# The four weight tiles of mixer B's second group are multiplied with 130 token columns instead of 258

## The chip, the cores and the metric

The kernel runs on the eight cores of one Trainium2 chip. Every core runs the same program on its own data and no core waits for another, so the time of an execution is the time of its slowest core, in device microseconds (us). Lower is better.

## The reference, cut to what matters

One inference step of a decoder layer: a prompt of 512 tokens and eight decode tokens, model width 1024. A normalized input is multiplied with one large combined weight; the results feed two attention mixers, whose gated outputs are projected back.

```
h = RMSNorm_pre(x)
[qA kA vA fA zA | qB kB vB zB | gA gB] = h @ w_in
A: forgetting attention, 8 heads x 64
B: dilated causal attention, 3 head groups x 4 heads x 64,
   (window, dilation) = (128,1), (512,4), (2048,16)
x = x + RMSNorm_post((sigmoid(gA)*u_A + sigmoid(gB)*u_B) @ w_out)
x = x + sigmoid(x @ w_ple_gate) * RMSNorm_ple(p @ w_ple)
```

What matters here is kB and vB of mixer B's second group (dilation 4): 256 channels of keys and 256 of values.

## The kernel before, in words

**Tokens.** A core owns the 64 prompt tokens of one residue modulo 8, and one decode token. It holds all 512 prompt tokens as channels by tokens in h_hi and h_lo, `NT` = 514 columns: 2 lead-in columns for the decode token, its own 64 tokens, then the other residues. The residues are ordered so that the one that differs by 4 comes right behind its own. With dilation 4 the second group of mixer B only ever looks at these two residues, which are the first `NEAR` = 2 + 64 + 64 = 130 columns. Its keys kN and values vN are buffers of 130 columns.

**Products.** Each fp32 operand is split into a high part (ScalarE, `hi_part`, L941) and a low part (VectorE, `lo_part`, L1120), both of type fp32r, and a product is three matmuls, hi\*hi, hi\*lo and lo\*hi (`product`, L586). A matmul brings its own weight load (LDWEIGHTS) with it.

**Tiles.** The weights come in tiles of 128 by 1024 values, in the order of the list `SCHED`. For a narrow tile (names KA, VA, KB, VB, KN, VN with a number) the weights are the stationary operand, 128 columns wide, and the tokens are the moving one: eight chunks of the model width by three matmuls make 24 matmuls for each half of the tokens, and each half accumulates in a PSUM bank of its own. The halves are 258 and 256 columns. The tiles KN0, KN1, VN0, VN1 are those of the second group; each has one job (one bank), so only the first half is multiplied: 24 matmuls with 258 moving columns. For a wide tile the 66 own tokens are stationary and 512 weight columns move.

```
LEAD_IN = 2
OWN = LEAD_IN + MINE
NEAR = OWN + MINE
HALVES = ((0, NT // 2 + 1), (NT // 2 + 1, NT))
...
         "KB1", "oA3", "later", "VB1", "KO", "KN0", "KN1", "tKO", "vtB", "VN0", "VN1", "sB0", "vtN", "G1", "pB0", "sB1", "srow", "G2", "oB0",
```

**Around the tiles.** Each engine walks through `SCHED` in order. On TensorE KN0 and KN1 follow the wide tiles of KO; then come transposes (tKO at L751, vtB at L763), then VN0 and VN1, then the scores of mixer B (sB0: L785 for the first group, L787 for kN, L788 for the third), a transpose of vN (vtN, L859) and the wide tiles of G1. VectorE takes the result of each narrow tile out of PSUM (`narrow_out`, L1358). For the second group it reads 130 columns only, so the other 128 that were multiplied are used by nobody. Between these it computes the low parts of coming tiles; a high part may be written once TensorE has finished the tile that held the slot (4 slots, 6 from VN1 on), and the weight loads from memory (SP's queue, L429) run ahead over 9 raw slots from KO on. After sB0 VectorE forms the row maxima (L1244 on), ScalarE the exponentials (L1012), VectorE divides (L1261) and TensorE transposes (L795).

Of the kernel before, what the change touches and what calls it, by code (L numbers as in the profile page):

```python
# [57 lines left out]
NEAR = OWN + MINE  # L58
# [162 lines left out]
def build(nc, A, O):  # L221
    with ExitStack() as ctx:
# [339 lines left out]
        def _(pe):  # L562
            mm = nc.tensor.matmul

            def open_job(job):
                k = JOB[job]
                if k >= NPJ:
                    pe.wait_ge(s_free[k % NPJ], k // NPJ)
                return pj[k % NPJ]
# [13 lines left out]
            def product(out, lhs, rhs, first, last):  # L583

                for i, (a, b) in enumerate(((0, 0), (0, 1), (1, 0))):
                    ins = mm(out, lhs[a], rhs[b], start=first and i == 0, stop=last and i == 2)  # L586
                return ins

            def stationary(n, c):

                return hi_of(n)[:, c * P:(c + 1) * P], lo_of(n)[:, c * P:(c + 1) * P]

            def moving(n, k, c0=0, c1=GRP):

                return hi_of(n)[:, k * GRP + c0:k * GRP + c1], lo_of(n)[:, k * GRP + c0:k * GRP + c1]
# [36 lines left out]
            def inverse_roots():  # L632

                pe.wait_ge(S["root"], 1)
                b0, b1 = open_score("rs0"), open_score("rs1")
                spread(b0[:, 0:P], rs[:, 0:1])
                spread(b0[:, P:2 * P], rs[:, 1:2]).then_inc(S["score"], 1)
                spread(b1[:, 0:P], rs[:, 2:3])
                spread(b1[:, P:2 * P], rs[:, 3:4])
                mm(b1[:, 2 * P:2 * P + 2], rs[:, 4:5].to_broadcast([P, P]), ident[:, P - 2:P], start=True, stop=True).then_inc(S["score"], 1)  # L640
# [17 lines left out]
            def project(s):  # L658
                n0 = TILE0[s]
                if s in NARROW:  # L660
                    pe.wait_ge(*lo_done[n0])
                    for (lo, hi), job in zip(HALVES, JOBS_OF[s]):
                        b = open_job(job)
                        for c in range(DC):
                            if job == "VA0b" and c == DC // 2:
                                inverse_roots()
                            ins = product(b[:, 0:hi - lo], stationary(n0, c), (h_hi[:, c, lo:hi], h_lo[:, c, lo:hi]), c == 0, c == DC - 1)
                        ins.then_inc(S["job"], 1)
                    return
                if s[:3] == "out":  # L670

                    banks = [open_job(j) if s == "out0" else pj[JOB[j] % NPJ] for j in JOBS_OF["out1"]]
                    pe.wait_ge(S["ml"], int(s[3]) + 1)
                    for i in range(TILES_OF[s]):
                        k, half = divmod(i, 2) if s == "out0" else (i % 2, i // 2)
                        if s == "out0" and i == PAIR:
                            merged_to_channels("tm1")
                        pe.wait_ge(*lo_done[n0 + i])
                        for j in range(PAIR):
                            c = DC // 2 * int(s[3]) + PAIR * k + j  # L680
                            ins = product(banks[half][0:OWN, :], (m_hi[:, c, :], m_lo[:, c, :]), moving(n0 + i, j), c == 0, c == DC - 1)
                        ins.then_inc(S["job"] if s == "out1" and i % PAIR else S["tile"], 1)
                    return
                if s == "ple":
                    pe.wait_ge(S["pl"], 1)
                    for i, job in enumerate(JOBS_OF[s]):
                        pe.wait_ge(*lo_done[n0 + i])
                        b = open_job(job)
                        for j in range(PAIR):
                            ins = product(b[0:OWN, :], (p_hi[:, j, :], p_lo[:, j, :]), moving(n0 + i, j), j == 0, j == PAIR - 1)  # L690
                        ins.then_inc(S["job"], 1)
                    return
                if s[:2] == "br":

                    pe.wait_ge(S["ogl"], 1)
                    banks = [open_job(j) for j in JOBS_OF[s]]
                    for i in range(TILES_OF[s]):
                        if s == "br1" and i == 2:
                            merged_to_channels("tm0")
                        pe.wait_ge(*lo_done[n0 + i])  # L700
                        for j in range(PAIR):
                            c = PAIR * i + j
                            first, last = c in (0, AW // P), c in (AW // P - 1, NZ - 1)
                            ins = product(banks[c >= AW // P][0:OWN, :], (og_hi[:, c, :], og_lo[:, c, :]), moving(n0 + i, j), first, last)
                        ins.then_inc(S["tile"] if i == 0 else S["job"], 1)
                    return
                if s == "fin1":
                    banks = [open_job(j) for j in JOBS_OF[s]]
                    last = TILES_OF[s] - 1
                    for i in range(TILES_OF[s]):  # L710
                        pe.wait_ge(*lo_done[n0 + i])
                        order = [(q, j) for q in range(2) for j in range(PAIR)] if i == last else [(q, j) for j in range(PAIR) for q in range(2)]
                        for q, j in order:
                            c = PAIR * i + j
                            ins = product(banks[q][0:OWN, 0:GRP // 2], (m_hi[:, c, :], m_lo[:, c, :]), moving(n0 + i, j, q * GRP // 2, (q + 1) * GRP // 2), c == 0, c == DC - 1)
                            if c == DC - 1:
                                ins.then_inc(S["job"], 1)
                        if i < last:
                            ins.then_inc(S["tile"], 1)
                    return  # L720
                b = open_job(s)
                if s == "fin0":
                    pe.wait_ge(S["ml"], 3)
                for i in range(TILES_OF[s]):
                    if s == "G3" and i == 1:
                        own_heads()
                    pe.wait_ge(*lo_done[n0 + i])
                    if s == "fin0" and i == TILES_OF[s] // 2:
                        pe.wait_ge(S["ml"], 4)
                    for j in range(PAIR):  # L730
                        c = PAIR * i + j
                        x = (m_hi[:, c, :], m_lo[:, c, :]) if s[:3] == "fin" else (h_hi[:, c, 0:OWN], h_lo[:, c, 0:OWN])
                        ins = product(b[0:OWN, :], x, moving(n0 + i, j), c == 0, c == DC - 1)
                    ins.then_inc(S["job"] if i == TILES_OF[s] - 1 else S["tile"], 1)

            def own_heads():

                moved(pe, "svalA")
                moved(pe, "svalB")
                b = open_turn("ssum")  # L740
                for k in range(AP_):
                    mm(b[:, k:k + 1], row_a[:, k * P:(k + 1) * P], ones[0:AH, 0:1], start=True, stop=True)
                for k in range(BP):
                    ins = mm(b[:, AP_ + k:AP_ + k + 1], row_b[:, k * P:(k + 1) * P], ones[0:BH, 0:1], start=True, stop=True)
                ins.then_inc(S["use"], 1)
# [8 lines left out]
            def merged_to_channels(s):  # L754
                pe.wait_ge(S["part"], int(s[2]) + 1)
                to_channels(s, [merged[:, c * P:(c + 1) * P] for c in range(4 * int(s[2]), 4 * int(s[2]) + 4)])
# [63 lines left out]
            for s in SCHED:  # L820
# [9 lines left out]
                elif s == "slots":  # L830
                    slot_products()
                elif TILES_OF[s]:
                    project(s)
                elif s == "tQA":
                    emptied(pe, "QA")
# [732 lines left out]
```

## Time and profile before

| | |
|---|---|
| time, median of 3 runs | 255.44 us (255.3 to 257.08) |
| time of the profiled execution | 257.43 us |
| its span, first to last instruction of the slowest core (core 2) | 255.6 us |
| spans of the eight cores | 252.2 to 255.6 us |
| TensorE matmuls busy | 237.4 us, 93% |
| TensorE weight loads busy | 179.9 us, 70% |
| VectorE busy | 165.2 us, 65% |
| ScalarE busy | 130.0 us, 51% |

The profile is one execution, seen on its slowest core. TensorE has two rows: the matmuls themselves and the weight loads, which overlap them. The end of a matmul is modelled, so two matmuls in a row overlap in the records; what a matmul costs in a stream is the distance between the starts of two of them. The granted clock is the share of TensorE's full clock (2.4 GHz) that the chip let through. L numbers are lines of the kernel. Plain fp32 matmuls (L785, L787, L742 and others) leave two records each, the fp32r ones of L586 one.

### The profile page before, as it was taken

How to read it: one execution, taken by the hardware profiler on the slowest of the kernel's cores; microseconds unless marked ns; L12 is line 12 of the kernel's file. 1: busy time of each engine (PE TensorE's matmuls, PEld its weight loads, DVE VectorE, ACT ScalarE, POOL GpSimd, SP SyncE). 2: the span in 40 equal slices, each digit the busy share in tenths (PEclk: the TensorE clock that was granted, in tenths of full speed). 3: DMA queues.
4: the chain of work that ended last, by engine and by line, in shares of the span. 5: the costliest groups of instructions: out<-in, count | busy, mean ns of one | idle time of the engine just before them, and what ended most of it. 6: DMA issues, size and time to landing. Idle time of an engine off the chain costs nothing.

```text
span 255.6 us, 3757 instructions; the slowest of 8 cores (252.2 to 255.6 us)
## 1 busy us (share of the span) xinstructions
PE 237.4 (93%) x1418; PEld 179.9 (70%) x1418; DVE 165.2 (65%) x297; ACT 130.0 (51%) x196; POOL 37.1 (15%) x51
## 2 busy tenths in 40 slices
PE   7699999898999999899999999998979997798894
PEld 6488959846796978596889969965664554454474
DVE  1587897975547414831595478449940699869792
ACT  3778188232527243624352176363906196295751
POOL 2033089000000039193000000000000030000000
PEclk9998899999999999999998898889977998698699
DMA  4998849999834828999989839927660239999001
GB/s 92 295 273 287 222 130 297 163 200 271 276 129 106 261 77 228 249 249 205 179 260 303 280 112 310 319 87 219 202 233 3 85 55 270 339 340 258 12 0 42
DMA packets 17286, 50.60 MB, mean 198 GB/s; under 512 B 4673, under 2 KB 4933, under 8 KB 17124
## 3 DMA queue, kind: packets, MB, share of 16 engines
q1 hardware_dynamic: 14852, 43.12, 57.4%
q0 software_dynamic: 2128, 7.20, 13.4%
q8 instruction: 11, 0.18, 0.3%
q14 instruction: 7, 0.06, 0.1%
q10 hardware_dynamic: 288, 0.04, 0.1%
HBM read 49.38 MB, written 3.32 MB: 206 GB/s over the span
## 4 chain that ended last, share of the span: by engine, by line
PE 57%; DVE 26%; ACT 5%; issue 4%; DMA 4%; SPq 3%; DVEq 0%; ACTq 0%
PE pj L586 41%; DVE w_lo L1120 13%; DMA xT<-in_xT 4%; ACT w_hi L941 3%; PE tr L814 2%; SPq L449 2%; PE tr L922 2%; PE sc L775 1%; PE sc L774 1%; PE tr L763 1%; PE tr L751 1%; PE tr L795 1%; PE sc L785 1%; DVE probT L1268 1%; PE tr L599 1%
## 5 line engine op out<-in xcount | busy, mean ns | idle before, releaser
L1120 DVE TENSOR_TENSOR w_lo<-w_raw,w_hi 128x1024 fp32r<-128x1024 f32 x75 | 89.5, 1223 | 30.1 <-ACT w_hi L941 29.9
L941 ACT ACTIVATE w_hi<-w_raw 128x1024 fp32r<-128x1024 f32 x75 | 76.8, 1051 | 32.1 <-PE pj L586 26.8
L586 PE MATMUL pj<-h_hi,w_hi 128*128 128x258 f32 (+1 forms) x224 | 65.9, 294 | 0.2 <-DVE w_lo L1150 0.2
L586 PE MATMUL pj<-h_hi,w_lo 128*128 128x258 f32 (+1 forms) x224 | 64.6, 289 | 0.0
L586 PE MATMUL pj<-h_lo,w_hi 128*128 128x258 f32 (+1 forms) x224 | 64.4, 288 | 0.0
L586 PEld LDWEIGHTS pj<-h_hi,w_hi 128*128 128x128 f32 x224 | 44.0, 197 | 3.2 <-issue 1.5
L586 PEld LDWEIGHTS pj<-h_lo,w_hi 128*128 128x128 f32 x224 | 44.2, 197 | 0.0
L586 PEld LDWEIGHTS pj<-h_hi,w_lo 128*128 128x128 f32 x224 | 44.2, 197 | 0.0
L586 PE MATMUL pj<-w_hi,h_hi 128*66 128x512 f32 x72 | 29.4, 409 | 0.8 <-DVE w_lo L1120 0.8
L586 PE MATMUL pj<-w_hi,h_lo 128*66 128x512 f32 x72 | 28.9, 401 | 0.0
L586 PE MATMUL pj<-w_lo,h_hi 128*66 128x512 f32 x72 | 28.8, 400 | 0.0
L586 PE MATMUL pj<-w_hi,m_hi 128*66 128x512 f32 (+1 forms) x40 | 15.6, 391 | 2.5 <-DVE st_a L1310 2.0
L1012 ACT ACTIVATE prob<-prob,neg_max 128x512 f32<-128x512 f32 (+1 forms) x6 | 4.7, 778 | 24.3 <-DVE neg_max L1237 15.3
L586 PEld LDWEIGHTS pj<-w_hi,h_hi 128*66 128x66 f32 x72 | 10.1, 141 | 8.9 <-DVE w_lo L1120 1.4
L586 PE MATMUL pj<-w_hi,m_lo 128*66 128x512 f32 (+1 forms) x40 | 15.6, 390 | 0.0
L586 PE MATMUL pj<-w_lo,m_hi 128*66 128x512 f32 (+1 forms) x40 | 15.5, 388 | 0.0
L586 PEld LDWEIGHTS pj<-w_hi,h_lo 128*66 128x66 f32 x72 | 10.1, 140 | 7.0
L586 PEld LDWEIGHTS pj<-w_lo,h_hi 128*66 128x66 f32 x72 | 10.1, 140 | 5.9
L542 POOL DMA_DIRECT2D x_own<-in_xo x1 | 0.6, 598 | 88.8 <-PE pj L586 88.8
L586 PEld LDWEIGHTS pj<-w_hi,m_hi 128*66 128x66 f32 x40 | 6.2, 154 | 5.8 <-issue 4.1
L1080 ACT ACTIVATE oT<-tr 64x64 f32<-64x64 f32 x6 | 1.3, 218 | 17.1 <-PE tr L814 9.0
L1145 DVE SCALAR_TENSOR_TENSOR h_lo<-xT,g_pre,h_hi 128x514 fp32r<-128x514 f32 x8 | 6.0, 752 | 6.2 <-ACT h_hi L949 6.2
(298 smaller groups left out, 333.2 us busy)
## 6 DMA issues: line engine op xcount, KB each, us to landing
w_raw<-in_w SPq DMA_DIRECT2D x75, 512.0 KB, 7.1
xT<-in_xT SPq DMA_DIRECT2D x8, 257.0 KB, 7.6
out_buf<-in_buf POOLq DMA_DIRECT2D x6, 256.0 KB, 12.9
out_buf<-in_buf POOLq DMA_DIRECT2D x3, 254.0 KB, 12.2
toep<-gen_dram POOLq DMA_DIRECT2D x4, 176.0 KB, 11.3
w_raw<-in_w SPq DMA_DIRECT2D x2, 256.0 KB, 6.0
kv_buf<-in_buf POOLq DMA_DIRECT2D x2, 256.0 KB, 6.2
x_own<-in_xo POOLq DMA_DIRECT2D x1, 264.0 KB, 6.5
```

Source lines behind the costliest of these rows:

```text
L449: sp.dma_start(xT[:, c, :], A["xT"][:, c, :]).then_inc(s_x[c], 16)
L586: ins = mm(out, lhs[a], rhs[b], start=first and i == 0, stop=last and i == 2)
L599: return mm(out, col.to_broadcast([P, P]), ident, start=True, stop=True)
L751: ins = nc.tensor.transpose(b[:, k * OWN:(k + 1) * OWN], src, ident[0:OWN, 0:OWN])
L763: ins = nc.tensor.transpose(b[:, k * P:(k + 1) * P], v[:, LEAD_IN + k * P:LEAD_IN + (k + 1) * P], ident)
L774: mm(b[:, :], qA[:, p, :, :].rearrange("p h q -> p (h q)"), kA[:, p, LEAD_IN:NT], start=True, stop=False)
L814: ins = mm(b[:, 0:P], v[:, p, k, :], probT[u % 2][:, k, :], start=k == 0, stop=u < AP_ and k == KB - 1)
L922: ins = mm(b[0:AH, 0:AW], prob_s[:, p * AH:(p + 1) * AH], kv_past[:, p, AW:2 * AW], start=p == 0, stop=p == PAGES - 1)
L941: af(hi_of(n)[:, :], raw(n)[:, :], ACT.Copy).then_inc(S["hi"], 1)
L1012: af(prob[u % 2][:, 0:w], prob[u % 2][:, 0:w], ACT.Exp, bias=nm, scale=-1.0, accum_out=den[:, 0, u % 2:u % 2 + 1]).then_inc(S["ex"], 1)
L1120: V.tensor_tensor(lo_of(n)[:, :], raw(n)[:, :], hi_of(n)[:, :].bitcast(F32), ALU.subtract).then_inc(S["lo_v"], 1)
L1145: V.scalar_tensor_tensor(h_lo[:, c, :], xT[:, c, :], g_pre[:, c:c + 1], h_hi[:, c, :].bitcast(F32), ALU.mult, ALU.subtract).then_inc(S["hl ...
```

## The change

The first columns `hi - lo` of the one half that the four tiles use become 130 instead of 258. Everything else is the same: the number of matmuls and of weight loads, the order, the waits, and what VectorE reads.

```diff
                 if s in NARROW:
                     pe.wait_ge(*lo_done[n0])
                     for (lo, hi), job in zip(HALVES, JOBS_OF[s]):
+                        hi = NEAR if s[1] == "N" else hi
                         b = open_job(job)
                         for c in range(DC):
                             if job == "VA0b" and c == DC // 2:
```

## Rows read from the trace of the kernel before

**Rows 1.** The cores: span and mean granted clock, the slowest core.
```profile
core 2: 255.6 us, clock 0.923
```

**Rows 2.** The page's clock digits, 40 slices of 6.4 us, tenths of full speed.
```profile
PEclk9998899999999999999998898889977998698699
```

**Rows 3.** Chain that ended last, from 139 us: start, length, what, how many.
```profile
139.33 18.54 PE pj L586 x120
...
159.38 6.40 PE pj L586 x48
165.78 1.05 PE sc L785 x2
...
170.74 2.36 DVE w_lo L1120 x2
...
174.72 0.88 PE sc L785 x2
```

**Rows 4.** Who waited for whom, 150 to 168 us: sum, times, longest.
```profile
ACT w_hi L941 <- PE pj L586: 2.6, 3, 1.7
...
DVE vN L1358 <- PE pj L586: 1.2, 2, 0.8
```

**Rows 5.** Single matmuls of KN0, KN1, VN0 and VN1: start, recorded length.
```profile
151.77 0.28 PE L586 MATMUL pj<-h_hi,w_hi 128*128 128x258 f32 x1
...
154.67 0.28 PE L586 MATMUL pj<-h_hi,w_hi 128*128 128x258 f32 x1
...
159.34 0.30 PE L586 MATMUL pj<-h_lo,w_hi 128*128 128x258 f32 x1
...
165.48 0.30 PE L586 MATMUL pj<-h_hi,w_lo 128*128 128x258 f32 x1
```

**Rows 6.** Stretches, core 0 first, then core 2: engines' busy time, then clock.
```profile
151.80:157.70 5.90, 5.90 (x48) 5.65 (x48) 4.62 (x9) 3.88 (x8) 0.00 (x0) 0.87 0.98 302
...
151.80:157.70 5.90, 5.90 (x50) 5.90 (x49) 5.25 (x6) 4.48 (x5) 0.00 (x0) 0.96 0.91 261
159.20:165.60 6.40, 6.40 (x50) 6.40 (x49) 2.82 (x5) 2.70 (x4) 0.00 (x0) 0.81 0.98 328
184.66:188.07 3.41, 1.68 (x17) 1.21 (x15) 3.32 (x6) 0.91 (x3) 0.00 (x0) 1.00 0.56 155
188.07:191.48 3.41, 3.41 (x19) 3.39 (x19) 0.33 (x3) 0.00 (x0) 0.00 (x0) 0.50 0.78 291
```

**Rows 7.** Weight loads of matmuls with one moving column: start, length of all.
```profile
21.54 1.42 PEld L629 LDWEIGHTS tr<-const,sq_sum 128*128 128x128 f32 x10
...
188.13 1.78 PEld L913 LDWEIGHTS tr<-row_a,const 8*128 8x128 f32 x8
...
200.67 0.96 PEld L742 LDWEIGHTS tr<-const,row_a 8*128 8x128 f32 x8 [0.40 <-issue]
```

**Rows 8.** The same groups over the whole span: busy us, mean ns of one.
```profile
L913 PEld LDWEIGHTS tr<-row_a,const 8*128 8x128 f32 x8 | 1.8, 323 | 0.0
L629 PEld LDWEIGHTS tr<-const,sq_sum 128*128 128x128 f32 x10 | 1.4, 223 | 0.0
...
L742 PEld LDWEIGHTS tr<-const,row_a 8*128 8x128 f32 x8 | 1.0, 186 | 0.4 <-issue 0.4
```

**Rows 9.** Weight loads of the fp32r matmuls, 128 and 8 wide: ns min/median/max.
```profile
L586 PEld LDWEIGHTS pj<-h_hi,w_hi x224: 186/189/223, 8.6 to 165.1; 128*128 128x128 f32 x112
...
L586 PEld LDWEIGHTS pj<-h_hi,wf_hi x16: 85/88/97, 7.5 to 20.3; 128*8 128x8 f32 x16
```

**Rows 10.** Single fp32r matmuls at full clock: 8-wide and 128-wide weights, then 512 columns.
```profile
10.83 0.28 PE L586 MATMUL pj<-h_hi,wf_hi 128*8 128x258 f32 x1 [1.20 <-DVE h_lo L1145]
...
11.54 0.28 PE L586 MATMUL pj<-h_hi,w_hi 128*128 128x258 f32 x1
...
178.79 0.39 PE L586 MATMUL pj<-w_hi,h_hi 128*66 128x512 f32 x1
...
182.94 0.39 PE L586 MATMUL pj<-w_hi,h_hi 128*66 128x512 f32 x1
```

## The prediction

> **What bounds the kernel now.** I read the cores first: core 2 is the slowest, 255.6 us [rows 1]; it is the core of all rows unless I say otherwise. Then the chain that ended last, for the stretch of the four tiles. It runs through TensorE without a break: 18.54 us of projections that end with KN0 and KN1, 1.5 us of transposes, 6.40 us for VN0 and VN1 (48 matmuls), then the scores of mixer B [rows 3]. So a microsecond saved or lost in these tiles moves sB0 by as much. Behind sB0 the chain goes over to VectorE and ScalarE (the low parts at 170.74 are an example [rows 3]), but that work hangs on the scores, so it moves with them. I looked for a cover that would swallow the change: who waited for whom between 150 and 168 us. ScalarE waited for TensorE to give back weight slots, 2.6 us in three waits, and VectorE for the results of VN, 1.2 us in two [rows 4]; TensorE itself has no row there. The reader should see that TensorE is the late one and both others stand ready. No engine waited for a weight transfer there either.
>
> **What is removed.** 96 matmuls (4 tiles by 8 chunks by 3) stream 130 columns instead of 258. What matters is the distance between two starts, not the recorded length. In KN0 the 24 steps from 151.77 to 154.67 took 2.90 us, 0.1208 us each; in VN0 and VN1 the 46 steps from 159.34 to 165.48 took 6.14 us, 0.1335 us each [rows 5]. The two differ by the granted clock: VN ran at 0.81 of the full 2.4 GHz, the stretch of KN had a mean of 0.96 [rows 6]. A mean of 0.96 between levels 1.00 and 0.81 says that about four fifths of KN's 48 matmuls, 38, ran at full clock; with 10 more of KN and the 48 of VN, 58 ran at 0.81.
>
> If only the stream counted, the new distance would follow from how the distance grows with columns. At full clock 258 columns cost 0.118 us (six steps from 10.83 to 11.54) and 512 columns 0.2306 us (18 steps from 178.79 to 182.94) [rows 10], 0.00044 us a column; 130 columns would cost 0.062 us, about half.
>
> **What stays.** Each matmul still loads 128 columns of weights, and this is where the saving ends. The trace has matmuls whose stream is next to nothing, one moving column, with 128-wide weights. At L629, in a slice with clock 0.8 [rows 2], ten loads take 1.42 us; less the length of one, 0.223 [rows 8], nine steps take 1.197 us: 0.1330 us each [rows 7]. At L742, where the slice stands at nine tenths or more, (0.96 - 0.186) / 7 = 0.1106 us [rows 2, 7, 8]. With nothing to stream, 128-wide weights still come no faster than every 0.133 or 0.111 us. The weight load is a floor under the distance, and it lies just under today's 0.1335 and 0.1208.
>
> Those loads belong to plain fp32 matmuls, the changed ones are fp32r. Do fp32r weights load as slowly? A load of them 128 wide has a median of 189 ns, one 8 wide 88 ns [rows 9]: 101 ns for 120 columns, 0.84 ns a column, 108 ns for 128 columns. The lengths at the two clocks are the same 186 and 223 for both types [rows 8, 9]. So I take the fp32 floor for fp32r.
>
> The Trainium skill speaks on both sides here. Its page "TensorE: Matmul & The Clock Gate", section "LDWEIGHTS (loading the stationary operand)", gives the columns divided by 1.2 as the nanoseconds of a load, 107 for 128 columns, and this case's 0.111 us at L742 agrees. The same page, section "Back-to-back issue gap", says that a stream of load and matmul pairs with 128 columns sustains about 81 ns each. By that the 38 steps at full clock would save 40 ns each and, as an estimate, the others about as much: a gain of some 4 us instead of the fraction below. No row here has such a short distance with 128-wide weights; it is a rival below.
>
> **The sum.** 38 x (0.1208 - 0.1106) = 0.39 us; 58 x (0.1335 - 0.1330) = 0.03 us. Together 0.4 us. Bounds: no gain at all if fp32r loads are a little slower than fp32 ones, 6.1 us if the load doesn't bind (rival 1), and a loss if short fp32r streams are slower than long ones (rival 2). I take the floor, because the rows with one column are the nearest to a short stream over 128-wide weights.
>
> Edits with one answer: VectorE's reads are unchanged; the last matmul's drain is the same; the waits are the same, and nothing is queued differently. TensorE gives weight slots back up to 0.2 us earlier for each tile, which ScalarE takes. Memory traffic was heavy beside VN (0.98 of the DMA engines' time [rows 6]), yet the raw slots run so far ahead that half a microsecond doesn't reach them. Behind VN1, vtN waits for VectorE's read of vN; 1.5 us of scores lie between and hide it still.
>
> The profiled execution took 257.43 us for a span of 255.6, 1.8 us around it. It would become 257.0; it lies 2 us above the median of 255.44, so I apply the difference to the median: **255.0**.
>
> **The clock** is the unknown beside this. With half the columns the array does less in 12 us. Two things could come of it. It may be granted more: VN stood at 0.81, and core 0 already had 0.87 in KN [rows 6]. If the 58 steps at 0.81 went to full clock they would cost 0.1106, 0.0229 us less each, 1.3 us on core 2, and up to 96 x 0.0229 = 2.2 us on a core whose four tiles all ran at 0.81. Or it may fall to the lower level, 1.2 GHz: after 3.41 us in which TensorE was busy for 1.68 the clock was 0.50 for the next 3.41 [rows 6]. The distance is then that of L913, (1.78 - 0.323) / 7 = 0.208 us [rows 7, 8]. But this trace shows that fall only behind stretches with idle time or tiny matmuls, and the four tiles leave neither.
>
> **The rivals.**
> 1. *The load doesn't bind.* fp32r loads overlap better than the fp32 ones at L629 and L742, and the stream of 130 columns decides: 0.062 us at full clock, and 0.1335 x 130 / 258 = 0.067 us at 0.81. 38 x 0.059 + 58 x 0.066 = 6.1 us less: 249.3. For it: loads overlap matmuls, and 128-wide weights cost the same 0.118 us as 8-wide ones [rows 10]. Against it: the same floor at both clocks in [rows 7], proportional to the clock. By the 81 ns of the Trainium skill's page on TensorE the time would be about 251.
> 2. *Short fp32r streams lose their speed* (the other side). Every fp32r matmul in this kernel moves at least 256 columns; below that the trace is silent. The nearest other rate is that of plain fp32: 512 columns in two records take 1.05 us at 0.81 and 0.88 us at full clock [rows 3], 2.05 and 1.7 ns a column. If 130 columns are streamed at that rate, a matmul takes 0.267 and 0.22 us: 58 x 0.1335 + 38 x 0.102 = 11.6 us more, all on TensorE's stretch: 267.0. It turns slower as soon as a column costs over 1.03 ns at 0.81, twice the present cost. For it: nothing but the silence of the trace below 256 columns. Against it: one record a matmul, so no second pass is expected.
> 3. *The clock falls to 1.2 GHz* within the tiles: 24 to 48 matmuls at 0.208 instead of 0.1335, 1.8 to 3.6 us more: 257 to 259.
> 4. *The clock rises*: 0.4 plus 0.7 to 2.2 us less: 252.9 to 254.3, say 253.8.
>
> That the change doesn't do what it says I leave out: the tiles' only readers take 130 columns.
>
> **How the numbers follow.** Floor as now, clock as now: 0.50, 254.3 to 255.6. Clock rises: 0.21. Clock falls: 0.09. The load doesn't bind: 0.06. Short streams slow: 0.14. The range reaches from the fourth rival's lower end to the third's upper one, 252.7 to 258.9, and leaves out the first and second, 0.20. A measurement of this kernel can tell about 1% from no change, 2.6 us. Faster by more: rival 1 and a tail of rival 4, 0.09. Slower by more: rival 2 and part of 3, 0.18. Same: 0.73.
>
> **What would show it.** Weight loads of KN and VN still 0.111 us apart at full clock and 0.133 at 0.81, while the recorded length of the matmuls shrinks by some 50 to 70 ns: the floor. Distances near 0.065: rival 1. Near 0.22 to 0.27, or two records for each matmul: rival 2. Distances of 0.208 with clock 0.50: rival 3. The floor's 0.133 gone from VN with clock 1.00: rival 4. VectorE's and ScalarE's rows should only shift. I am wrong if fp32r has a limit of its own in the matmuls' length that no row here exercises.

## The result, and the profile after

| | before | after |
|---|---|---|
| time, median (9 executions each) | 255.94 us (255.3 to 269.6) | 254.33 us (253.08 to 255.12) |
| time of the profiled execution | 257.43 us | 253.08 us |
| its span | 255.6 us | 251.2 us |
| ratio of the times | | 0.9922 [0.9897, 0.9947] |

By the ratio the time fell by 0.8%, 2.0 us; the two medians lie 1.6 us apart. The median is inside the range. It stands just where two of my cases meet: 254.33 is the lower end of the 254.3 to 255.6 that I held likeliest, and the upper end of the 252.9 to 254.3 of a rising clock, so the time alone does not tell them apart. The two profiled executions lie 4.4 us apart, over twice the gain, so the profiles show more than the usual difference. Where a chip held some cores at a lower clock in most executions of both kernels, as in one of the comparisons below, I give the mean span of the cores of its undisturbed dies instead of a ratio.

I read the profile after in the order in which I had read the one before. First the cores and the page's clock digits, against [rows 1, 2]; cores 0 and 2 share the longest span.

```profile
core 0: 251.2 us, clock 0.950
...
core 2: 251.2 us, clock 0.949
```

```profile
PEclk9998999999999999999998999999997998798599
```

The mean clock of core 2 is 0.949 instead of 0.923. The digits show where: the slice at 141 us and the three from 153 to 172 us read 8 before and 9 now, the one at 185 us 7 and 9. The clock also differs where the instructions are the same, so the clock has to be watched in every view that follows.

The chain that ended last, core 2, from 139 us, against [rows 3] (start, length, what, how many):

```profile
139.24 16.87 PE pj L586 x120
...
156.37 0.44 PE tr L764 x4
156.90 0.63 PE tr L764 x4
157.53 5.31 PE pj L586 x48
162.84 0.91 PE sc L786 x2
...
167.66 2.36 DVE w_lo L1121 x2
```

sB0 starts at 162.84 instead of 165.78, 2.94 us earlier, and the chain has no new member. The parts: VN 6.40 to 5.31, so 1.09; projections with KN 18.54 to 16.87, so 1.67; start and transposes 0.09 each. But only a part of the 1.67 lies in KN. The first matmul of KN0 starts at 150.63 now and at 151.77 before [rows 5], 1.14 us earlier, and up to there the code is the same: KN itself gave 0.62. Behind sB0 another 1.4 us are gone (span less start of sB0: 89.8 before, 88.4 now), where nothing was changed either; the clock up to 180 us was 0.93 and is 1.00, from 180 to 200 us 0.83 and 0.91.

Who waited for whom, core 2, 149 to 165 us, against [rows 4] (sum, times, longest):

```profile
ACT w_hi L942 <- PE pj L586: 1.8, 3, 1.1
...
DVE vN L1359 <- PE pj L586: 0.3, 1, 0.3
```

The others still stand ready for TensorE, for shorter: 1.8 us instead of 2.6, and 0.3 instead of 1.2. No engine became the new bound.

Single matmuls of KN0, KN1 and of VN0, VN1, core 2, against [rows 5] (start, recorded length), then the stretches they lie in, against [rows 6] (busy time of PE, PEld, DVE, ACT, POOL, then clock, DMA share, GB/s):

```profile
150.80 0.28 PE L586 MATMUL pj<-h_hi,w_lo 128*128 128x130 f32 x1
...
155.83 0.27 PE L586 MATMUL pj<-h_hi,w_lo 128*128 128x130 f32 x1
...
157.43 0.27 PE L586 MATMUL pj<-h_lo,w_hi 128*128 128x130 f32 x1
...
162.56 0.27 PE L586 MATMUL pj<-h_hi,w_lo 128*128 128x130 f32 x1
```

```profile
150.60:155.90 5.30, 5.30 (x49) 5.26 (x47) 4.63 (x4) 4.47 (x5) 0.00 (x0) 1.00 0.83 243
157.30:162.60 5.30, 5.30 (x51) 5.30 (x48) 3.19 (x8) 2.75 (x4) 0.00 (x0) 1.00 0.94 302
```

45 steps take 5.03 us, 46 steps 5.13 us: 0.1118 and 0.1115 us a matmul, both at clock 1.00. Before it was 0.1208 and 0.1335. Half the columns saved 8% of the distance at full clock, and PEld is busy for 5.26 and 5.30 of 5.30 us. The loads stand as far apart as the matmuls; three steps of them from VN0, core 2:

```profile
157.59 0.19 PEld L586 LDWEIGHTS pj<-h_hi,w_hi 128*128 128x128 f32 x1
...
157.92 0.19 PEld L586 LDWEIGHTS pj<-h_hi,w_hi 128*128 128x128 f32 x1
```

That is the floor of [rows 7], measured there with one moving column as 0.1106. The recorded length, grouped by form for core 2, 150 to 163 us (busy, mean ns):

```profile
L586 PE MATMUL pj<-h_lo,w_hi 128*128 128x130 f32 x32 | 8.8, 275 | 0.0
```

275 ns, where [rows 5] had 280 to 300. Half the columns took under a tenth of it.

### The profile page after: what moved, and what is told of

Its sections match the earlier page's. It is cut to its first block, busy times and chain, and to the rows that moved or that the text cites. A ratio compares the mean times of both kernels' runs of the same rounds, so it can differ in the third digit from the quotient of the medians.

```text
span 251.2 us, 3757 instructions; the slowest of 8 cores (248.9 to 251.2 us)
## 1 busy us (share of the span) xinstructions
PE 232.5 (93%) x1418; PEld 174.3 (69%) x1418; DVE 164.9 (66%) x297; ACT 129.9 (52%) x196; POOL 37.1 (15%) x51
## 4 chain that ended last, share of the span: by engine, by line
PE 57%; DVE 26%; ACT 5%; issue 4%; DMA 4%; SPq 3%; DVEq 0%; ACTq 0%
PE pj L586 41%; DVE w_lo L1121 13%; DMA xT<-in_xT 4%; ACT w_hi L942 3%; SPq L449 2%; PE tr L815 2%; PE tr L923 2%; PE sc L776 1%; PE tr L752 1%; PE sc L775 1%; PE tr L764 1%; PE tr L796 1%; DVE probT L1269 1%; PE tr L599 1%; PE sc L786 1%
## 5 line engine op out<-in xcount | busy, mean ns | idle before, releaser
L586 PE MATMUL pj<-h_hi,w_hi 128*128 128x258 f32 (+2 forms) x224 | 64.9, 290 | 1.1 <-DVE w_lo L1151 1.1
L586 PE MATMUL pj<-h_hi,w_lo 128*128 128x258 f32 (+2 forms) x224 | 63.6, 284 | 0.0
L586 PE MATMUL pj<-h_lo,w_hi 128*128 128x258 f32 (+2 forms) x224 | 63.4, 283 | 0.0
L586 PEld LDWEIGHTS pj<-h_hi,w_hi 128*128 128x128 f32 x224 | 43.3, 193 | 4.1 <-issue 1.5
L586 PEld LDWEIGHTS pj<-h_lo,w_hi 128*128 128x128 f32 x224 | 43.4, 194 | 0.0
L586 PEld LDWEIGHTS pj<-h_hi,w_lo 128*128 128x128 f32 x224 | 43.3, 193 | 0.0
L1013 ACT ACTIVATE prob<-prob,neg_max 128x512 f32<-128x512 f32 (+1 forms) x6 | 4.7, 778 | 23.9 <-DVE neg_max L1238 15.4
L1238 DVE CUSTOM_DVE_ANT_0 prob<-mask,sc 128x512 f32<-128x512 f32 x4 | 2.7, 684 | 10.4 <-PE sc L776 10.4
```

What stands on the lines that cost most here:

```text
L1013: af(prob[u % 2][:, 0:w], prob[u % 2][:, 0:w], ACT.Exp, bias=nm, scale=-1.0, accum_out=den[:, 0, u % 2:u % 2 + 1]).then_inc(S["ex"], 1)
L1238: tt(out=prob[i][:, 0:SEQ], in0=mask[:, :], in1=b[:, :], scale=-1.0, scalar=3e38, op0=ALU.add, op1=ALU.min, accum_out=nm(0)).then_inc(S["m ...
```

## The experiments

Edits are shown against the changed kernel. "Before" is always the kernel before, run on the same chip beside the edited one. The first four shared one chip and 29 executions of before, 255.68 us.

**Fewer columns still: 66.** The tokens of the other residue are left out of KN and VN, so 64 columns of keys and values are not computed.

```diff
-                        hi = NEAR if s[1] == "N" else hi
+                        hi = OWN if s[1] == "N" else hi
```

> The four tiles stream 66 columns instead of 130; the 64 tokens behind them are left out of kN and vN. Load-floor theory: the weight load of 128 columns sets the distance of two matmuls, so it stays 0.111 us at full clock (0.133 at 0.81) although the stream halves again; time within 0.5 us of the changed kernel (254.3), at most the clock helps a little more. Stream theory: the distance falls by the 64 columns left out, to about 0.085 us, 96 x 0.027 = 2.6 us less than the changed kernel.

Measured: 261.71 us in 6 executions, ratio 1.0217 [1.0151, 1.0282], slower by 5.6 us. The single matmuls of core 0, KN0 on, and then the stretches:

```profile
150.00 0.28 PE L586 MATMUL pj<-h_hi,w_hi 128*128 128x66 f32 x1
...
153.01 0.29 PE L586 MATMUL pj<-h_hi,w_hi 128*128 128x66 f32 x1
...
153.54 0.40 PE L586 MATMUL pj<-h_hi,w_hi 128*128 128x66 f32 x1
...
154.82 0.40 PE L586 MATMUL pj<-h_hi,w_hi 128*128 128x66 f32 x1
```

```profile
149.00:153.00 4.00, 4.00 (x38) 3.96 (x37) 3.29 (x3) 3.76 (x6) 0.00 (x0) 1.00 0.73 254
153.40:160.00 6.60, 6.60 (x35) 6.56 (x34) 3.40 (x8) 2.83 (x6) 0.00 (x0) 0.50 1.02 313
```

Two things are in these rows. At clock 1.00, 27 steps take 3.01 us, 0.1115 each, the same as with 130 columns: the weight load sets the distance, and nothing is to be had from fewer columns. Then the clock falls to 0.50 (1.2 GHz) although TensorE was busy for all 4.00 us ahead, and the next 6 steps take 1.28 us, 0.213 each. All eight cores of this profile show it, from 151 to 155 us on, for 17 to 20 us. This is my third rival, close to the price that I gave it (0.208), and it comes at 66 columns and not at 130. I had dismissed it because the trace before showed the fall only behind idle time and tiny matmuls. The ends of matmuls are modelled, so "busy for all 4.00 us" says that they came without a pause, not that columns moved all that time. Both theories of my expectation had a time at or below that of the changed kernel, and missed by 7 us.

**More columns: 194.** 64 more tokens that nobody reads.

```diff
-                        hi = NEAR if s[1] == "N" else hi
+                        hi = NEAR + MINE if s[1] == "N" else hi
```

> The four tiles stream 194 columns, half way between 130 and 258; the extra 64 are used by nobody. Load-floor theory: distance 0.111 us at full clock as with 130. Clock theory (the granted clock rises because the array streams less): the cores' clock between 140 and 170 us lies between that of before (0.81 to 1.00, mostly 0.81 to 0.9) and that of after (1.00), and the time between 254.3 and 255.9. If the clock depends on the order of runs or on chance, it shows no such order.

Measured: 254.04 us in 12 executions, ratio 0.9929 [0.989, 0.9969]. Core 2, KN0:

```profile
149.77 0.27 PE L586 MATMUL pj<-h_hi,w_hi 128*128 128x194 f32 x1
...
151.78 0.28 PE L586 MATMUL pj<-h_hi,w_hi 128*128 128x194 f32 x1
```

18 steps in 2.01 us, 0.1117 each. From 66 to 194 columns the distance is flat. From 130 to 194 so is the gain: 194 columns give here what 130 gave in the first comparison. By the clock theory of the expectation the clock had to lie between that of the two kernels; in this profile it stood at 1.00 from 150 to 163 us on all eight cores, as with 130 columns.

**Only two of the four tiles.** First KN alone narrow, then VN alone.

```diff
-                        hi = NEAR if s[1] == "N" else hi
+                        hi = NEAR if s[:2] == "KN" else hi
```

> Only KN0 and KN1 stream 130 columns, VN0 and VN1 258. Floor alone: 48 x 0.009 = 0.4 us at full clock at most, 255.5. Clock theory: the lighter stretch is shorter; the clock falls to 0.81 again in or behind VN, and the gain is half or less of the whole one: 254.9 to 255.6.

```diff
-                        hi = NEAR if s[1] == "N" else hi
+                        hi = NEAR if s[:2] == "VN" else hi
```

> Only VN0 and VN1 stream 130 columns. Floor alone: the same as for KN, 255.5. Clock theory: before, most cores were at 0.81 from 150 to 165 us, begun in or ahead of KN; if such a spell once begun lasts some 11 to 15 us, VN's lighter stream comes too late and the gain is smaller than with KN only, 255.3 to 255.9; if the clock follows the stream at once, VN runs at full clock and gains 1 us, 254.9.

Measured: KN alone 255.34 us, ratio 0.998 [0.9942, 1.0017]; VN alone 255.86 us, 1.0001 [0.9958, 1.0044], 12 executions each. Neither can be told from no change. Their profiles differ in the clock; core 0, 150 to 165 us, KN alone and then VN alone:

```profile
150.00:165.00 15.00, 14.92 (x116) 13.35 (x116) 9.75 (x22) 8.00 (x13) 0.00 (x0) 1.00 0.97 291
```

```profile
150.00:165.00 15.00, 15.00 (x114) 14.25 (x113) 10.39 (x14) 9.08 (x12) 0.00 (x0) 0.87 0.96 300
```

With KN wide the clock falls to 0.81 from 153 to 155 us on in six of eight cores; with KN narrow it stays at 1.00 in all eight, where the expectation had it fall in or behind VN. These are one profile of each, and not like ones: that of KN alone took 253.91 us, 1.4 less than its median, that of VN alone 257.25, 1.4 more. The mean clock over all executions (less one of VN alone that took 264.98 us) doesn't hang on one profile and shows the same order more weakly: 0.951 before, 0.950 with VN alone, 0.954 with KN alone and 0.956 with 194 columns (standard error 0.001 each).

VN alone also has what no other profile has, 130 columns at the clock of 0.81, here core 0, VN0 and VN1:

```profile
158.90 0.30 PE L586 MATMUL pj<-h_lo,w_hi 128*128 128x130 f32 x1
...
165.03 0.30 PE L586 MATMUL pj<-h_hi,w_lo 128*128 128x130 f32 x1
```

46 steps take 6.13 us, 0.1333 each, where 258 columns took 0.1335 [rows 5]. At 0.81 fewer columns save nothing as long as the clock stays there, as the sum had it; and 130 columns did not bring the clock back by themselves within these tiles.

**The change and the kernel before, once more, on a second chip.** No edit.

> The changed kernel once more, beside the kernel before on the same chip. Floor plus clock: 1 to 2.5 us less than before in the comparison; weight loads of the four tiles 0.111 us apart wherever the clock is full; no fall to 0.50 within them. If the 2 us of the first comparison were chance, the ratio is 0.998 or nearer to one (the 0.4 us of the floor alone).

> The kernel before as a second profile of its own. Clock theory: spells at 0.81 between 130 and 170 us on most cores, as in the first profile, and a ratio of 1.000. If this profile has the full clock through the stretch, the spells of the first one were not the kernel's habit, and what the change gains is the floor, 96 x 0.009 = 0.9 us.

Measured: in most executions of both kernels two or more cores of this chip ran at a mean clock of some 0.88. On dies without such cores the mean span was 250.01 us with the change and 250.66 without, 0.65 less, at equal mean clocks (0.968). The standard error of this difference is 0.3, so it is only just clear of chance. The kernel before, run against itself, gave 1.0011 [0.9968, 1.0054]. The profile of the kernel before has clock 1.00 on all eight cores from 139 to 163 us; the chain of core 2:

```profile
157.30 5.79 PE pj L586 x48
```

This is VN of the kernel before at full clock: 5.79 us, where [rows 3] had 6.40 at 0.81 and the changed kernel has 5.31. So 0.81 is no fixed property of the kernel before, and the floor itself is worth 0.48 us in each pair of tiles.

**258 columns, all the same.** Each matmul still moves 258 columns, but it reads one token column 258 times; all other tokens are left out of KN and VN. It parts the number of columns from what is read and switched.

```diff
-                        hi = NEAR if s[1] == "N" else hi
...
-                            ins = product(b[:, 0:hi - lo], stationary(n0, c), (h_hi[:, c, lo:hi], h_lo[:, c, lo:hi]), c == 0, c == DC - 1)
+                            x = (h_hi[:, c, lo:hi], h_lo[:, c, lo:hi])
+                            if s[1] == "N":
+                                x = tuple(h[:, c, LEAD_IN:LEAD_IN + 1].to_broadcast([P, hi - lo]) for h in (h_hi, h_lo))
+                            ins = product(b[:, 0:hi - lo], stationary(n0, c), x, c == 0, c == DC - 1)
```

> The four tiles stream 258 columns as before, but all of them are one token's column, repeated (kN and vN then hold that one token, the others are left out). The streamed work has the old length, the values on the wires don't change. Distance 0.118 to 0.121 us at full clock. If the granted clock follows the number of columns, it is as before (0.95 mean of the cores over the run) and the time 255.5; if it follows what changes on the wires, spells at 0.81 vanish from the stretch and the time is 254.5 to 255.

Measured on the same chip: cores of undisturbed dies 249.56 us against 250.66 of before, 1.1 less (standard error 0.3), at clocks 0.970 and 0.968. Core 2, KN0 and KN1:

```profile
150.45 0.28 PE L586 MATMUL pj<-h_hi,w_hi 128*128 128x258 f32 x1
...
155.36 0.28 PE L586 MATMUL pj<-h_hi,w_lo 128*128 128x258 f32 x1
```

44 steps in 4.91 us, 0.1116 each: the floor, with 258 columns. The expectation of 0.118 to 0.121 us missed: the stream of 258 columns as such fits under the weight load. The 0.009 us that the kernel before pays on top at full clock come with reading 258 different columns; whether by their addresses or by their values, no run here parts. The other question of this run, whether it is the data that lower the clock, stayed open too: the profile of the kernel before had no 0.81 here. Two cores of this run, 4 and 5, fell to 0.81 long before the tiles (mean 0.86 from 100 to 139 us) and kept it through them, while cores 6 and 7 of the same die stood at 1.00. Core 4 in the tiles:

```profile
150.00:163.00 13.00, 13.00 (x88) 11.42 (x87) 8.97 (x12) 9.07 (x12) 0.00 (x0) 0.81 0.86 247
```

So one repeated column does not end such a spell once it is there.

**A third chip: the change, and two kernels that go on from it.**

> The changed kernel a third time, beside the kernel before on this chip. In the second comparison neither kernel showed a clock of 0.81 in its profile and the mean of the cores' spans fell by 0.6 us, which is the floor's share. If the clock is the other share, then on a chip that shows 0.81 in the stretch before the change the cores' mean falls by more than 1 us and the cores' mean clock rises; on one that doesn't, by 0.5 to 0.9 us with equal clocks.

Measured: 253.96 us in 12 executions against 253.86 in 23, ratio 0.9995 [0.997, 1.0019]. The cores' mean span was 249.71 against 250.20, 0.5 less (standard error 0.1), at clock 0.97 both. The cores are faster; the slowest of the eight is not, measurably.

Next, half the weight columns: only 64 of the 128 channels of each tile are computed, the others are left out. (A version that computes each tile in two halves of 64 channels gave no program that ran, so it has no time.)

```diff
+                            if s[1] == "N":
+                                w = [t[:, 0:HD] for t in stationary(n0, c)]
+                                ins = product(b[0:HD, 0:hi - lo], w, (h_hi[:, c, lo:hi], h_lo[:, c, lo:hi]), c == 0, c == DC - 1)
+                                continue
```

> The changed kernel with only 64 of the 128 weight columns loaded and multiplied in the four tiles (the other 64 channels of kN and vN are left out). Load-floor theory, 0.84 ns a weight column: the load takes about 0.054 us, below the stream of 130 columns, and the distance falls from 0.1115 to about 0.062 us. A fixed cost of each fp32r matmul with its own load: the distance stays 0.111 us.

Measured, one execution: 250.64 us, cores' mean 246.90 against 250.20. Core 2, KN:

```profile
149.82 0.22 PE L586 MATMUL pj<-h_hi,w_hi 128*64 128x130 f32 x1
...
151.99 0.23 PE L586 MATMUL pj<-h_hi,w_lo 128*64 128x130 f32 x1
```

35 steps in 2.17 us, 0.062 each. The same 130 columns, over weights half as wide, cost what I had worked out for the stream alone (0.062, from [rows 10]). A cost fixed for each matmul is out: the distance went down with the width of the weights, and the recorded length of a load from 0.19 to 0.13 us. Half the weight columns also mean half the result rows, and no run here parts these two; that it is the load is the reading that also fits the one-column rows of [rows 7]. The Trainium skill, page "TensorE: Matmul & The Clock Gate", section "LDWEIGHTS (loading the stationary operand)", gives the columns divided by 1.2 as the nanoseconds of a load, as an estimate 53 ns for 64 columns. That lies below 62, so by it the stream sets the distance here, and the trace agrees.

Last, the same weights for more columns. Two of the three matmuls of a product use w_hi. With h_hi and h_lo side by side they become one of 260 columns, so that a chunk needs two loads instead of three; VectorE adds the two halves when it takes the result out.

```diff
-        h_hi, h_lo = sb("h_hi", [P, DC, NT], F32R), sb("h_lo", [P, DC, NT], F32R)
+        h_both = sb("h_both", [P, 2, DC, NT], F32R)
+        h_hi, h_lo = h_both[:, 0, :, :], h_both[:, 1, :, :]
...
+                            if s[1] == "N":
+                                w_h, w_l = stationary(n0, c)
+                                mm(b[:, 0:2 * hi].rearrange("p (a t) -> p a t", t=hi), w_h, h_both[:, :, c, 0:hi], start=c == 0, stop=False)
+                                ins = mm(b[:, 0:hi], w_l, h_both[:, 0, c, 0:hi], start=False, stop=c == DC - 1)
+                                continue
...
-                    hi = min(hi, NEAR) if s[1] == "N" else hi
+                    if s[1] == "N":
+                        b, out = written(dve, job), dst[:, int(s[2]), 0:NEAR]
+                        link(V.tensor_copy(out, b[:, NEAR:2 * NEAR]))
+                        link(V.tensor_tensor(out, out, b[:, 0:NEAR], ALU.add))
+                        free(V.tensor_tensor(out, out, rs_bc[:, 0:NEAR], ALU.mult), job)
+                        continue
```

> The high and low part of the 130 token columns go through the high weights in one matmul of 260 columns, so a chunk has 2 weight loads instead of 3 (64 matmuls instead of 96); VectorE adds the two halves, two more operations for each tile. Load-floor theory: a chunk takes 0.118 (stream of 260) plus 0.111 (load) instead of 3 x 0.1115, so 32 x 0.105 = 3.3 us less than the changed kernel if nothing else is late; VectorE's additions, 8 of about 0.3 us, have room beside the tiles. If a fall of the clock or VectorE takes it back: within 1 us of the changed kernel.

Measured: 252.94 us in 12 executions against 253.86, ratio 0.9946 [0.9919, 0.9974]. It beats the kernel before by 1.4 us where the change alone gained nothing measurable. Core 2: KN's chunks, the stretch, and who waited:

```profile
149.84 0.33 PE L671 MATMUL pj<-h_both,w_hi 128*128 128x260 f32 x1
...
151.48 0.33 PE L671 MATMUL pj<-h_both,w_hi 128*128 128x260 f32 x1
```

```profile
150.00:162.00 12.00, 9.62 (x74) 8.24 (x73) 11.32 (x29) 6.01 (x9) 0.00 (x0) 1.00 0.99 300
```

```profile
PE tr L866 <- DVE vN L1368: 1.9, 2, 1.6
```

Seven chunks in 1.64 us, 0.234 each, instead of 3 x 0.1115 = 0.334. But now TensorE is busy for only 9.62 of 12 us and VectorE for 11.32, and TensorE waits for vN. The mean stretch of a core from the transposes ahead of KO to sB0 fell from 23.8 to 20.9 us, and the rest of the span grew from 88.5 to 91.1, with low parts still to be made. Of 2.9 us, 0.3 arrived beyond the change in these two profiles; over all executions but one of 267.09 us the cores' mean span is 0.7 us below that of the change (249.0 against 249.7). Low parts take 7.1 of VectorE's 11.32 us, and the two operations that this version adds to each tile about 2.3. The cover of the tiles is thin: once TensorE saves some 3 us here, VectorE bounds the stretch.

**A fourth comparison: the change and the kernel before.** The record gives this chip the number of the second one; whether it is the same chip at another time is not known.

> The changed kernel a fourth time, to see the two shares apart on one more chip. From the first products of the sampled rows (the line with later_tri) to sB0 the full-clock profiles took 24.7 us before and 23.8 after, whatever the chip; that 0.9 us is the floor's share and must be here again. If this chip limits the clock in the stretch before the change, the time falls by 1.5 to 2.5 us and the cores' mean clock rises by 0.004 or more; if not, by 0 to 0.9 us with equal clocks.

> The kernel before with a profile of its own on the same chip: 24.7 us from those products to sB0 where the clock is full, 26 us where it is at 0.81, and a ratio of 1.000.

Measured: 254.83 us with the change against 256.58, ratio 0.9973 [0.9929, 1.0018]; the mean span of all cores 250.83 against 251.97, 1.1 less (standard error 0.2), with clocks 0.956 and 0.952 (0.001 each). The kernel before against itself gave 1.0006 [0.9973, 1.004]. Its profile is the useful part, because one die was slowed and the other was not. The kernel before, core 0 (its whole die reads 0.82 to 0.85), and core 4 (its die reads 1.00):

```profile
151.00:162.00 11.00, 11.00 (x84) 10.61 (x83) 7.63 (x12) 7.34 (x11) 0.00 (x0) 0.82 0.99 305
180.00:200.00 20.00, 18.31 (x84) 11.19 (x82) 9.59 (x20) 9.68 (x16) 0.00 (x0) 0.83 0.34 106
...
151.00:162.00 11.00, 10.92 (x94) 10.71 (x93) 7.74 (x12) 6.91 (x10) 0.00 (x0) 1.00 0.99 298
```

The changed kernel in that comparison, core 0:

```profile
151.00:162.00 11.00, 10.92 (x99) 10.71 (x99) 8.02 (x13) 6.95 (x10) 0.00 (x0) 1.00 0.98 292
180.00:200.00 20.00, 18.32 (x95) 10.28 (x94) 9.09 (x25) 7.76 (x13) 0.00 (x0) 0.91 0.40 124
```

For each core I took the time from the start of the transposes of lfn (L886, L887 with the change) to the start of sB0. It holds KO, the four tiles and the transposes between. Here it is 25.68 us on core 0 and 24.70 on core 4 before (139.68 to 165.36, 137.95 to 162.65), and 23.82 and 23.78 after. That splits the gain: **0.9 us by the floor**, where both kernels have full clock, and **another 1.0 where the chip had slowed the die to 0.81**. Over all cores of each profile:

| profile | stretch, mean of 8 cores | cores below 0.95 clock in 150 to 163 us | span less stretch's end |
|---|---|---|---|
| before, first comparison | 26.1 us | 8 | 88.6 |
| before, second chip | 24.7 | 0 | 88.6 |
| before, fourth comparison | 25.2 | 4 | 89.0 |
| VN alone | 25.0 | 6 | 89.5 |
| KN alone | 24.3 | 0 | 88.4 |
| 194 columns | 23.8 | 0 | 88.8 |
| after, four profiles | 23.8 to 23.9 | 0, 0, 0, 0 | 88.1 to 89.3 |

## Why the prediction was right and where it was wrong

**TensorE bounds the stretch: right.** What the tiles gave moved sB0 one for one, and no engine took TensorE's place; it needed the 3 us of the merged version, with its additions, for VectorE to do so.

**The load is a floor, for fp32r too: right.** Forecast 0.1106 at full clock, measured 0.1115 to 0.1118, with 130, 66 and 194 columns and with 258 equal ones; forecast 0.1330 at 0.81, measured 0.1333 with 130. Halving the weights' width let it fall to 0.062. The first rival is out: the 81 ns that the Trainium skill (page "TensorE: Matmul & The Clock Gate", section "Back-to-back issue gap") gives for pairs with 128 columns would have been 30 ns below every distance measured here over 128-wide weights. The second is out as well: short fp32r streams lose no speed down to 66 columns at the same clock.

**The sum was the step that failed.** It put 38 of 96 matmuls at full clock, saved 0.0102 us on each and next to nothing on the 58 at 0.81: 0.4 us, "floor as now, clock as now". The floor term is right for one matmul (24.7 less 23.8 is 0.91 us, 0.0095 for each of 96), and so is the next to nothing at a clock that stays at 0.81, but the count was wrong, because it took the granted clock of one execution for a constant. In every profile of the changed kernel all eight cores ran the tiles at 1.00. On a core that had stood at 0.81, each matmul went from 0.1335 to 0.1115. That is the mechanism of rival 4, which I had at 0.21 with "say 253.8": the median is 254.33, the profiled execution 253.08. I had even written down its price, 1.3 us on core 2. That the median still touches the case I held likeliest is in part luck: it was the gain that was off, 2.0 us instead of 0.4, and the kernel before had come out 0.5 us above the 255.44 that I subtracted from.

**Not all of the 2.0 us need be the change's.** In the first pair of profiles 1.14 of core 2's 4.4 us fell ahead of KN0, where the same instructions ran at 0.84 and then at 0.99. In the third and fourth comparison the ratio is 0.9995 and 0.9973, both with 1 inside the interval. The gain of a core in the second to fourth is 0.5 to 1.1 us, and of that the time shows little, because it is set by the slowest of eight cores, and what lies behind sB0 differs by more than a microsecond between cores that run the same instructions: from 180 to 200 us three cores had a mean clock of 0.83 and five 0.91, in the profile of before on the second chip and in that of after on the third alike. So a forecast of 0.4 us was near the 0.65 and 0.5 us that a core gained on the second and third chip, and 1.6 us short in the first comparison.

**Does the change raise the clock?** Supported, not shown. Of 24 cores in the three profiles of before, 12 fell below 0.95 in the tiles; of 32 with the change, none; of 16 with 194 columns or KN alone, none; with VN alone, 6 of 8. But the cores of a profile fall together, so it is profiles that count (two of three before, none of four with the change), and on the second chip the kernel before had no fall to lose. Better is the mean clock over many executions, which rose from 0.951 to 0.956 with 194 columns and from 0.952 to 0.956 in the fourth comparison, three times its standard error and more. On the second and third chip, where the mean was 0.97, it did not rise. And fewer columns are no remedy by themselves: VN alone ran its 130 columns at 0.81, and two cores ran one repeated column at 0.81. The Trainium skill, page "TensorE: Matmul & The Clock Gate", section "Seeing it yourself", tells of a peak-current limit of 13/16 that takes a whole die and depends on the data. The 0.81 and the split between the dies in the fourth comparison agree with it; that it takes a whole die does not hold here, as cores 4 and 5 had 0.81 with one repeated column while cores 6 and 7 had 1.00. That it is the current that fewer columns lower, no run here shows. The one run that could have parted columns from data ran beside a profile of the kernel before that had no 0.81.

**Recorded length: wrong.** I expected it to shrink by 50 to 70 ns; it went from 283 to 275. The end of a matmul is modelled, and where the load sets the distance the length says little of the stream. The distance between starts does.

**The third rival** was no event of this change and is the cliff beside it: 64 columns fewer, and the kernel is 5.6 us slower than before instead of faster.

## What to carry to other kernels

A matmul that brings its own 128-wide weights costs at least its weight load, here 0.1115 us, so moving columns whose stream already fits under it (here 194) can be cut without gain; look for ways to use a load twice, as the merged product does, and then see which engine is next. Read the granted clock of the stretch in more than one execution before multiplying by it, and compute a saving at each level it may have. Cutting the moving columns further, with nothing gained in distance, can lose the clock: the runs with 130 and with 66 columns differ by some 7 us.

## What the runs showed of the hardware

- Over 128-wide fp32r weights the distance at full clock was 0.1115 us for 66, 130 and 194 columns and for 258 equal ones, and 0.1208 for 258 different ones; over 64-wide weights with 130 columns it was 0.062.
- TensorE's clock fell from full to 1.2 GHz in a stream without a gap (4.00 of 4.00 us busy) of matmuls with 66 moving columns, on all eight cores, for 17 to 20 us. With 130 it did not, in four profiles.
- The clock of 0.81 took all four cores of one die in the same stretch while the other die had 1.00, in the fourth comparison; in another profile it took only cores 4 and 5, from 112 us through the tiles, while 6 and 7 had 1.00. It differed between profiles of the same kernel.
- At 0.81 the distance was 0.1335 us with 258 columns, 0.1333 with 130 and 0.1333 with 258 equal ones.
